# Delta rule of a hybrid decoder trunk: keys' product with the state made in the top level's step, decay differences ahead of the exponentials, the solved values' input made per head

## The chip, the cores and the metric

The kernel runs on one core of one Trainium2 chip. The metric is the device time of one execution in microseconds. Three timed runs of the kernel before lie between 2595.2 and 2598.63 us, with a median of 2596.51 us.

## The reference

One inference step of a small decoder trunk with two layers, for a prompt group (1024 tokens) and a sample group (8 sequences of one token), all in 32-bit floats. The even layer has two mixers side by side: a gated DeltaNet with four heads of 128 and sliding-window attention. The odd layer has a gated linear attention. Each layer ends with an MLP with a squared ReLU. The change touches the gated DeltaNet of the prompt alone. The reference states it by chunks (the kernel takes chunks of 128 tokens, which gives the same result):

```python
G = jnp.cumsum(gi, -1)
decay = jnp.exp(jnp.where(tri_incl, G[..., :, None] - G[..., None, :], -jnp.inf))
kb = ki * bi[..., None]
M = jnp.einsum('bhid,bhjd->bhij', kb, ki) * decay * tri_strict
T = lax.linalg.triangular_solve(eye + M, ...)            # the inverse of eye + M
eG = jnp.exp(G)[..., None]
u = T @ (vi * bi[..., None])
w = T @ (kb * eG)
v_new = u - w @ S
attn = jnp.einsum('bhid,bhjd->bhij', qi, ki) * decay
o = (qi * eG) @ S + attn @ v_new
g_last = G[..., -1]
S = S * jnp.exp(g_last)[..., None, None] + jnp.einsum(
    'bhcd,bhce->bhde', ki * jnp.exp(g_last[..., None] - G)[..., None], v_new)
```

Here bi is the write strength (beta) and gi the log decay. The kernel uses that u - w @ S is T @ (beta * v - (beta * eG) * (k @ S)), so it needs one product of the keys with the state and one with the inverse.

## The kernel before

**Dense work.** The projections, the output projections and the MLP are one long list of tiles. A tile is a block of 1024 x 128 weights against the 512 (first half of the prompt) or 520 (second half with the samples) columns of activations. It has eight k, and each k is three matmuls (high and low parts of weights and activations, line 650), one slot. Around a tile, ScalarE makes `w_hi` of the next weights (line 540), VectorE makes `w_lo` (line 564) and takes the finished product out of PSUM, and for the tiles that feed the short convolution VectorE runs its taps in the slots 2 to 5 (lines 935 to 947).

**Mixers woven in.** The function `weave` runs on every engine alike. It goes through the dense list and, between slots, lets the current mixer phase make a step (a `yield` of its generator). The phase's `paces` say how many slots lie between this step and the next. So the order of instructions on each engine is fixed by hand: dense slots, a mixer step, dense slots again. TensorE waits in that order whenever a step's input isn't there.

**The delta rule.** `Delta` handles four chunks of the first half between dense projection tiles, and four chunks of the second half between output and MLP tiles. The names in the profile carry `delta_a` and `delta_b`. The steps of a chunk on TensorE are:

- the gates' columns are turned and the decay and beta rows spread over the partitions of PSUM banks 4 to 7 (lines 1321 and 1328);
- the products of keys with keys (`kk`), keys with queries (`qk`), and the transposes of keys and values (lines 1312, 1336, 1339). The first waits for ScalarE's `bb` and VectorE's `rest`;
- six levels of a block-wise inversion, each with an X product (`level`) and a Y product (`growth`). The last level joins the two halves of 64 rows: X at line 1387, Y at line 1415, whose result VectorE copies into the transposed inverse as `t6` (line 1552);
- keys times state (`ks`, line 1312), of which VectorE makes `past` (line 1557) and `left` (line 1559), the input of the solution;
- the solved values (`v`, line 1312, which waits for `left`), then the outputs and the state's increment (lines 1356, 1357 and 1312).

At a chunk's start ScalarE copies the gates' columns out (`cols`, line 1428) and takes the exponentials `ecols`, `egb` and `bb` (lines 1429 to 1431); VectorE waits for them, makes `beg` (line 1486), the four differences of decays (`diff`, line 1490), `el` (1493) and `rest` (1494); ScalarE takes the exponentials of the differences and of `rest` (lines 1433 and 1435). A table load of ScalarE has the line of the activation that needs it. The buffer `bb` is called `past_part` in the profile, `vb` is `v_beta`, `dec` is `decay`, `qeg` is `decay_cols`, `tt` is `inv_t`.

Semaphore counts follow the order of the names in the three `marks` lists, and a wait names a mark. The paces of a chunk are `[3, 4, 2] + [2, 2] * 6 + [1, 1, 2]`, 37 slots, in the first half, and `[6, 8, 4] + [4, 2] * 6 + [2, 2, 4]`, 62 slots, in the second.

Of the kernel before, what the change touches and what calls it, by code (L numbers as in the profile page):

```python
# [8 lines left out]
ALU = mybir.AluOpType  # L9
# [4 lines left out]
P = 128  # L14
# [6 lines left out]
HEADS = 4  # L21
# [12 lines left out]
LEVELS = 7  # L34
# [1219 lines left out]
class Delta(Phase):  # L1254
# [3 lines left out]
    def __init__(self, c, half, area):  # L1258
# [14 lines left out]
        self.T = c.marks("delta_by_tensor", "cols g beta kk qk kn vn " + " ".join(f"x{n} y{n}" for n in levels)  # L1273
                         + " ks v o d")
        self.S = c.marks("delta_by_scalar", "cols ecols egb bb dec rest " + " ".join(f"x{n}" for n in range(1, TOP))
                         + " x5 diagonal x6 v o")
        self.V = c.marks("delta_by_vector", "beg diff el rest decb mt blocks part0 t0 n0 parts att kdc vb "
                         + " ".join(f"inv{n}" if n != 3 else "qeg inv3" for n in range(1, TOP)) + " first0 first1 t5 t6 past left s")
        self.cleared = c.sem(f"delta_{half.name}_cleared")
        if half is FIRST:  # L1280
            block = [3, 4, 2] + [2, 2] * (LEVELS - 1) + [1, 1, 2]
        else:
            block = [6, 8, 4] + [4, 2] * (LEVELS - 1) + [2, 2, 4]
# [17 lines left out]
    def tensor(self, pe):  # L1301
# [13 lines left out]
        for b in half.blocks:  # L1315
# [27 lines left out]
            for level in range(1, LEVELS):  # L1343
                self.level(pe, b, level, did)
                yield
                self.growth(pe, b, level, did)
                yield
            products(A, k, self.state).then_inc(*did("ks"))
            yield
            pe.wait_ge(V.sem, V.at(b, "left"))  # L1350
# [68 lines left out]
    def scalar(self, act):  # L1419
# [4 lines left out]
        for b in half.blocks:  # L1424
# [3 lines left out]
            a(self.cols[:], cols, ACT.Copy).then_inc(*did("cols"))  # L1428
            a(self.ecols[:], cols, ACT.Exp).then_inc(*did("ecols"))
            a(self.qeg[:], c.ps[:, 4:8, 0:P], ACT.Exp).then_inc(*did("egb"))  # L1430
            a(self.bb[:], c.ps[:, 4:8, P:2 * P], ACT.Exp).then_inc(*did("bb"))
            act.wait_ge(V.sem, V.at(b, "diff"))
            a(self.dec[:], self.dec[:], ACT.Exp).then_inc(*did("dec"))
            act.wait_ge(V.sem, V.at(b, "rest"))
# [23 lines left out]
            yield  # L1458
# [7 lines left out]
    def vector(self, dve):  # L1466
# [16 lines left out]
        for b in half.blocks:  # L1483
            did, at = Turn(self.V, b), self.V
            dve.wait_ge(S.sem, S.at(b, "ecols"))
            v.tensor_tensor(self.beg[:], self.ecols[:, 0:HEADS], self.ecols[:, HEADS:2 * HEADS], ALU.mult
                            ).then_inc(*did("beg"))
            dve.wait_ge(S.sem, S.at(b, "bb"))
# [3 lines left out]
            last.then_inc(*did("diff"))  # L1492
            v.tensor_copy(self.el[:], self.qeg[:, :, P - 1]).then_inc(*did("el"))
            v.tensor_tensor(self.rest[:], c.ps[:, 4:8, P - 1], self.cols[:, 0:HEADS], ALU.subtract).then_inc(*did("rest"))
# [30 lines left out]
            for level in range(1, LEVELS):  # L1525
# [5 lines left out]
                if level == 3:  # L1531
                    v.tensor_tensor(self.qeg[:], proj[:, T_Q:T_Q + HEADS, half.tokens(b)], self.qeg[:], ALU.mult
                                    ).then_inc(*did("qeg"))
                yield
# [20 lines left out]
            dve.wait_ge(T.sem, T.at(b, "ks"))  # L1555
# [1713 lines left out]
```

## Time and profile before

| what | value |
|---|---|
| median of three runs | 2596.51 us |
| the profiled execution's own time | 2597.32 us |
| its span, first to last instruction | 2595.6 us |
| TensorE busy | 2552.2 us (98%) |
| VectorE busy | 1373.5 us (53%) |
| ScalarE busy | 1001.1 us (39%) |
| GpSimd busy | 283.7 us (11%) |
| mean granted clock of TensorE | 0.996 |
| HBM traffic | 103 GB/s over the span |

The time is that of TensorE nearly everywhere. The page's chain of work that ended last is 92% TensorE, 80% of it the dense line 650. What is not TensorE's work is its waiting: the difference between span and busy time. The views used below name the engine, the line, the output and the inputs of each instruction, its start and duration in microseconds, and in square brackets how long its engine sat idle before it and what released it. A "PE MATMUL ... x16" merges sixteen pieces of matmuls in a row; a 32-bit product of one head is two pieces.

### The profile page before, as it was taken

To read this page: it belongs to the slowest core of one execution; us is meant where nothing else is said; L and a number is where in the kernel's file an instruction comes from. 1 tells how busy PE (TensorE), PEld (TensorE's weight loads), DVE (VectorE), ACT (ScalarE), POOL (GpSimd) and SP (SyncE) were. 2 spreads that over 40 slices of the span, in tenths; PEclk is the share of its full clock that TensorE was granted. 3 is DMA by queue.
4 is the path that set the end of the run, shared out by engine and by line. 5 is a ranking of instruction groups with operands and counts; after the bars stand their busy time and mean duration, and the time that the engine had idled before them with its cause. 6 is when DMAs were issued, how large, how long until landed. Compare 5 with 4: busy or idle time off the path is not lost.

```text
span 2595.6 us, 49434 instructions
## 1 busy us (share of the span) xinstructions
PE 2552.2 (98%) x21576; PEld 2246.0 (87%) x21576; DVE 1373.5 (53%) x2119; ACT 1001.1 (39%) x1504; POOL 283.7 (11%) x287
## 2 busy tenths in 40 slices
PE   8999999999999999999999999999999999999998
PEld 6678897777778778899999999988877789999998
DVE  5656656555365674465544355466455445433444
ACT  4334266423254451453333242344343234422332
POOL 0210003000000120242200020233101002000001
PEclk9999999999999999999999999999999999999999
DMA  7535342222342443222223334322254434333332
GB/s 230 155 99 181 91 127 88 73 66 70 101 114 73 116 142 97 75 75 82 75 82 96 90 103 137 87 77 75 81 163 130 127 92 122 90 90 92 97 90 82
DMA packets 435487, 268.43 MB, mean 103 GB/s; under 512 B 12550, under 2 KB 421629, under 8 KB 434752
## 3 DMA queue, kind: packets, MB, share of 16 engines
q1 hardware_dynamic: 435272, 265.27, 35.2%
q8 instruction: 171, 2.80, 0.5%
q14 instruction: 44, 0.36, 0.1%
HBM read 232.91 MB, written 33.16 MB: 103 GB/s over the span
## 4 chain that ended last, share of the span: by engine, by line
PE 92%; DVE 3%; ACT 2%; issue 1%; DMA 0%; POOL 0%; SPq 0%; DVEq 0%; ACTq 0%; POOLq 0%
PE ps L650 80%; PE ps L1312 1%; PE ps L2669 1%; PE ps L2668 1%; PE ps L2672 1%; PE ps L2650 1%; PE ps L1858 1%; ACT w_hi L540 1%; PE ps L1875 1%; PE ps L1847 0%; PE ps L1405 0%; PE ps L1381 0%; DVE w_lo L564 0%; PE ps L1407 0%; PE ps L1356 0%
## 5 line engine op out<-in xcount | busy, mean ns | idle before, releaser
L540 ACT ACTIVATE w_hi<-w_raw 128x1024 fp32r<-128x1024 f32 x384 | 406.7, 1059 | 1155.6 <-PE ps L650 1143.7
L650 PE MATMUL ps<-act_hi,w_hi 128*128 128x260 f32 (+1 forms) x2688 | 737.9, 329 | 3.1 <-DVE w_lo L564 1.1
L650 PE MATMUL ps<-act_hi,w_lo 128*128 128x260 f32 (+1 forms) x2688 | 715.4, 321 | 0.0
L650 PE MATMUL ps<-act_lo,w_hi 128*128 128x260 f32 (+1 forms) x2688 | 713.6, 320 | 0.0
L564 DVE TENSOR_TENSOR w_lo<-w_raw,w_hi 128x1024 fp32r<-128x1024 f32 x361 | 443.4, 1228 | 143.3 <-ACT w_hi L540 141.0
L650 PEld LDWEIGHTS ps<-act_hi,w_hi 128*128 128x128 f32 x2688 | 444.6, 188 | 58.8 <-issue 15.6
L650 PEld LDWEIGHTS ps<-act_hi,w_lo 128*128 128x128 f32 x2688 | 444.9, 188 | 40.5
L650 PEld LDWEIGHTS ps<-act_lo,w_hi 128*128 128x128 f32 x2688 | 444.8, 188 | 35.9 <-issue 1.0
L882 DVE TENSOR_TENSOR x<-x,ps 128x512 f32<-128x512 f32 (+1 forms) x160 | 110.4, 690 | 343.4 <-PE ps L650 343.1
L650 PE MATMUL ps<-op_hi_b,w_hi 128*128 128x260 f32 x1280 | 260.3, 285 | 2.5 <-DVE op_lo_b L859 2.5
L650 PE MATMUL ps<-op_hi_a,w_hi 128*128 128x512 f32 x640 | 260.9, 408 | 0.8 <-DVE op_lo_a L859 0.8
L650 PE MATMUL ps<-op_hi_b,w_lo 128*128 128x260 f32 x1280 | 258.5, 284 | 0.0
L650 PE MATMUL ps<-op_lo_b,w_hi 128*128 128x260 f32 x1280 | 258.0, 283 | 0.0
L650 PE MATMUL ps<-op_hi_a,w_lo 128*128 128x512 f32 x640 | 253.3, 396 | 0.0
L650 PE MATMUL ps<-op_lo_a,w_hi 128*128 128x512 f32 x640 | 252.8, 395 | 0.0
L886 DVE SCALAR_TENSOR_TENSOR hidden<-ps,rb 128x520 f32<-128x520 f32 (+1 forms) x128 | 88.8, 694 | 253.1 <-PE ps L650 237.5
L650 PEld LDWEIGHTS ps<-op_hi_b,w_hi 128*128 128x128 f32 x1280 | 198.2, 189 | 3.7 <-DVE op_lo_b L859 2.7
L650 PEld LDWEIGHTS ps<-op_hi_b,w_lo 128*128 128x128 f32 x1280 | 198.0, 189 | 0.0
L650 PEld LDWEIGHTS ps<-op_lo_b,w_hi 128*128 128x128 f32 x1280 | 197.4, 189 | 0.0
L650 PEld LDWEIGHTS ps<-op_hi_a,w_hi 128*128 128x128 f32 x640 | 120.8, 189 | 34.2 <-issue 5.5
L650 PEld LDWEIGHTS ps<-op_hi_a,w_lo 128*128 128x128 f32 x640 | 120.7, 189 | 28.3
L650 PEld LDWEIGHTS ps<-op_lo_a,w_hi 128*128 128x128 f32 x640 | 120.9, 189 | 25.0
(582 smaller groups left out, 2471.8 us busy)
## 6 DMA issues: line engine op xcount, KB each, us to landing
w_raw<-mlp_w_up SPq DMA_DIRECT2D x128, 512.0 KB, 4.2
w_raw<-mlp_w_down SPq DMA_DIRECT2D x128, 512.0 KB, 3.8
w_raw<-gla_w_in SPq DMA_DIRECT2D x48, 512.0 KB, 3.9
w_raw<-even_w_in SPq DMA_DIRECT2D x44, 512.0 KB, 4.5
lo_store<-w_lo SPq DMA_DIRECT2D x23, 512.0 KB, 5.2
w_lo<-lo_store SPq DMA_DIRECT2D x23, 512.0 KB, 3.4
w_raw<-even_w_out SPq DMA_DIRECT2D x16, 512.0 KB, 4.2
w_raw<-gla_w_out SPq DMA_DIRECT2D x16, 512.0 KB, 3.9
```

The costliest lines, as they stand in the source:

```text
L540: c.nc.scalar.activation(c.w_hi[:, slot], c.w_raw[:, slot], ACT.Copy).then_inc(c.hi_done, 1)
L564: ops.tensor_tensor(c.w_lo[:, slot], c.w_raw[:, slot], c.w_hi[:, slot].bitcast(F32), ALU.subtract).then_inc(c.lo_done, 1)
L650: last = t.matmul(c.ps[:, bank + i, 0:half.width], w[:, slot, k, :], x[:, k, half.cols(i)], start=(k == 0 and n == 0), stop=(k == KT - 1 a ...
L882: v.tensor_tensor(x, x, product, ALU.add).then_inc(c.evac_done, 1)
L886: v.scalar_tensor_tensor(out=half.folded(c.h[:, tile.t % 2, 0:n]), in0=product, scalar=0.0, in1=rb, op0=ALU.max, op1=ALU.mult).then_inc(c. ...
L1312: last = t.matmul(out[:, h], left[:, h], right[:, h], start=True, stop=True)
L1858: last = t.matmul(c.ps[rows, 4, (h // 2) * P:(h // 2 + 1) * P], self.vn[:, slot if a else 1 - slot, kv * HD:(kv + 1) * HD], self.pt[h // 4 ...
L1875: last = t.matmul(c.ps[:, bank, at + a * P:at + (a + 1) * P], proj[rows, T_SQ + h // 2, tok], self.kx[rows, slot if a else 1 - slot, swapped],
L2650: last = t.matmul(heads(out[:, 0:2 * BLK])[blk, h], w[:, h, blk], late, start=True, stop=True)
L2668: t.matmul(out, self.state[:, h, j * P:(j + 1) * P], self.qeg[:, h], start=True, stop=False)
L2669: last = t.matmul(out, self.vn[:, i], self.att[:, h], start=False, stop=True)
L2672: last = t.matmul(c.ps[:, 6 + h // 2, (h % 2) * GDV:(h % 2 + 1) * GDV], self.kdn[:, h], self.vn[:, 2 * h:2 * h + 2], start=True, stop=True)
```

## The change

It has three parts.

1. At a chunk's start VectorE makes the differences and `rest` from `cols` alone, ahead of the exponentials, and ScalarE waits for `rest` between `cols` and `ecols` instead of for `diff` and `rest` later. `beg` moves behind them and gets a minus sign, and `el` waits for `egb`.
2. The keys' product with the state is issued in the top level's step, behind its X product. The step that held it goes: one slot less per chunk in the first half, two in the second, and one yield less in the lists of ScalarE and VectorE.
3. VectorE makes the solved values' input in the top level's step, in place of `past` and `left` of 512 columns each: four operations of 128 columns, one a head, (product) x (`beg`) + (`vb`). TensorE's solved-values product now waits for `t6`, which comes behind `left` on VectorE.

```diff
--- before.py
+++ after.py
@@ -1270,17 +1270,17 @@
         self.rest = area("chunk_rest", [P, HEADS])
         self.beg, self.el = area("beta_decay", [P, HEADS]), area("chunk_decay", [P, HEADS])
         levels = range(1, LEVELS)
-        self.T = c.marks("delta_by_tensor", "cols g beta kk qk kn vn " + " ".join(f"x{n} y{n}" for n in levels)
-                         + " ks v o d")
+        self.T = c.marks("delta_by_tensor", "cols g beta kk qk kn vn " + " ".join(f"x{n} y{n}" for n in levels[:-1])
+                         + f" x{LEVELS - 1} ks y{LEVELS - 1} v o d")
         self.S = c.marks("delta_by_scalar", "cols ecols egb bb dec rest " + " ".join(f"x{n}" for n in range(1, TOP))
                          + " x5 diagonal x6 v o")
-        self.V = c.marks("delta_by_vector", "beg diff el rest decb mt blocks part0 t0 n0 parts att kdc vb "
-                         + " ".join(f"inv{n}" if n != 3 else "qeg inv3" for n in range(1, TOP)) + " first0 first1 t5 t6 past left s")
+        self.V = c.marks("delta_by_vector", "diff rest beg el decb mt blocks part0 t0 n0 parts att kdc vb "
+                         + " ".join(f"inv{n}" if n != 3 else "qeg inv3" for n in range(1, TOP)) + " first0 first1 t5 left t6 s")
         self.cleared = c.sem(f"delta_{half.name}_cleared")
         if half is FIRST:
-            block = [3, 4, 2] + [2, 2] * (LEVELS - 1) + [1, 1, 2]
+            block = [3, 4, 2] + [2, 2] * (LEVELS - 1) + [1, 2]
         else:
-            block = [6, 8, 4] + [4, 2] * (LEVELS - 1) + [2, 2, 4]
+            block = [6, 8, 4] + [4, 2] * (LEVELS - 1) + [2, 4]
         self.paces = block * len(half.blocks)
 
     def over(self, eng):
@@ -1342,12 +1342,12 @@
             yield
             for level in range(1, LEVELS):
                 self.level(pe, b, level, did)
+                if level == LEVELS - 1:
+                    products(A, k, self.state).then_inc(*did("ks"))
                 yield
                 self.growth(pe, b, level, did)
                 yield
-            products(A, k, self.state).then_inc(*did("ks"))
-            yield
-            pe.wait_ge(V.sem, V.at(b, "left"))
+            pe.wait_ge(V.sem, V.at(b, "t6"))
             products(B, self.tt, self.vb).then_inc(*did("v"))
             yield
             pe.wait_ge(S.sem, S.at(b, "v"))
@@ -1426,12 +1426,11 @@
             act.wait_ge(T.sem, T.at(b, "beta"))
             cols = c.ps[:, 4, 2 * P:2 * P + 2 * HEADS]
             a(self.cols[:], cols, ACT.Copy).then_inc(*did("cols"))
+            act.wait_ge(V.sem, V.at(b, "rest"))
             a(self.ecols[:], cols, ACT.Exp).then_inc(*did("ecols"))
             a(self.qeg[:], c.ps[:, 4:8, 0:P], ACT.Exp).then_inc(*did("egb"))
             a(self.bb[:], c.ps[:, 4:8, P:2 * P], ACT.Exp).then_inc(*did("bb"))
-            act.wait_ge(V.sem, V.at(b, "diff"))
             a(self.dec[:], self.dec[:], ACT.Exp).then_inc(*did("dec"))
-            act.wait_ge(V.sem, V.at(b, "rest"))
             a(self.rest[:], self.rest[:], ACT.Exp).then_inc(*did("rest"))
             yield
             yield
@@ -1455,7 +1454,6 @@
                     last.then_inc(*did("diagonal"))
                 yield
                 yield
-            yield
             act.wait_ge(T.sem, T.at(b, "v"))
             a(self.vnw[:], B, ACT.Copy).then_inc(*did("v"))
             yield
@@ -1482,16 +1480,17 @@
         flat = [P, HEADS, BLK]
         for b in half.blocks:
             did, at = Turn(self.V, b), self.V
-            dve.wait_ge(S.sem, S.at(b, "ecols"))
-            v.tensor_tensor(self.beg[:], self.ecols[:, 0:HEADS], self.ecols[:, HEADS:2 * HEADS], ALU.mult
-                            ).then_inc(*did("beg"))
-            dve.wait_ge(S.sem, S.at(b, "bb"))
+            dve.wait_ge(S.sem, S.at(b, "cols"))
             for h in range(HEADS):
                 last = v.scalar_tensor_tensor(out=self.dec[:, h], in0=c.ps[:, 4 + h, 0:P], scalar=self.cols[:, h:h + 1],
                                               in1=c.causal[:], op0=ALU.subtract, op1=ALU.add)
             last.then_inc(*did("diff"))
+            v.tensor_tensor(self.rest[:], c.ps[:, 4:8, P - 1], self.cols[:, 0:HEADS], ALU.subtract).then_inc(*did("rest"))
+            dve.wait_ge(S.sem, S.at(b, "ecols"))
+            v.scalar_tensor_tensor(out=self.beg[:], in0=self.ecols[:, 0:HEADS], scalar=-1.0,
+                                   in1=self.ecols[:, HEADS:2 * HEADS], op0=ALU.mult, op1=ALU.mult).then_inc(*did("beg"))
+            dve.wait_ge(S.sem, S.at(b, "egb"))
             v.tensor_copy(self.el[:], self.qeg[:, :, P - 1]).then_inc(*did("el"))
-            v.tensor_tensor(self.rest[:], c.ps[:, 4:8, P - 1], self.cols[:, 0:HEADS], ALU.subtract).then_inc(*did("rest"))
             yield
             dve.wait_ge(S.sem, S.at(b, "dec"))
             v.scalar_tensor_tensor(out=self.bb[:], in0=self.dec[:], scalar=-1.0, in1=self.bb[:], op0=ALU.mult,
@@ -1531,6 +1530,13 @@
                 if level == 3:
                     v.tensor_tensor(self.qeg[:], proj[:, T_Q:T_Q + HEADS, half.tokens(b)], self.qeg[:], ALU.mult
                                     ).then_inc(*did("qeg"))
+                if level == LEVELS - 1:
+                    dve.wait_ge(T.sem, T.at(b, "ks"))
+                    dve.wait_ge(at.sem, at.at(b, "vb"))
+                    for h in range(HEADS):
+                        last = v.scalar_tensor_tensor(out=self.vb[:, h], in0=A[:, h], scalar=self.beg[:, h:h + 1],
+                                                      in1=self.vb[:, h], op0=ALU.mult, op1=ALU.add)
+                    last.then_inc(*did("left"))
                 yield
                 if level == TOP:
                     dve.wait_ge(at.sem, at.at(b, f"inv{level - 1}"))
@@ -1552,12 +1558,6 @@
                     v.tensor_copy(self.tt[early, :, late], Y[early, 0:HEADS * RUN].rearrange("p (h n) -> p h n", h=HEADS)
                                   ).then_inc(*did("t6"))
                 yield
-            dve.wait_ge(T.sem, T.at(b, "ks"))
-            dve.wait_ge(at.sem, at.at(b, "vb"))
-            v.tensor_tensor(self.past[:], A, per_head(self.beg[:]), ALU.mult).then_inc(*did("past"))
-            dve.wait_ge(at.sem, at.at(b, "past"))
-            v.tensor_tensor(self.vb[:], self.vb[:], self.past[:], ALU.subtract).then_inc(*did("left"))
-            yield
             yield
             dve.wait_ge(T.sem, T.at(b, "d"))
             if b:
```

## Rows read from the trace of the kernel before

**Rows 1.** The head of the page: span, and busy time of each engine
```profile
span 2595.6 us, 49434 instructions
PE 2552.2 (98%) x21576; PEld 2246.0 (87%) x21576; DVE 1373.5 (53%) x2119; ACT 1001.1 (39%) x1504; POOL 283.7 (11%) x287
```

**Rows 2.** TensorE's waits: line, what it waited for, us in total, times, longest
```profile
PE ps L1312 <- DVE delta_a_chunk_rest L1494: 4.8, 4, 1.8
PE ps L1312 <- DVE delta_a_v_beta L1559: 3.2, 4, 0.8
```

**Rows 3.** Groups by line: busy us, mean ns of one, idle time before them
```profile
L1312 PE MATMUL ps<-proj_b 128*128 128x128 f32 x64 | 7.8, 275 | 0.0
...
L1312 PE MATMUL ps<-delta_b_v_beta,delta_b_inv_t 128*128 128x128 f32 x32 | 4.6, 288 | 0.5
...
L564 DVE TENSOR_TENSOR w_lo<-w_raw,w_hi 128x1024 fp32r<-128x1024 f32 x361 | 443.4, 1228 | 143.3 <-ACT w_hi L540 141.0
```

**Rows 4.** In order of time: the first chunk's end (start us, us, engine line)
```profile
167.35 0.39 PE L650 MATMUL ps<-act_lo,w_hi 128*128 128x512 f32 x1
167.57 0.40 PE L650 MATMUL ps<-act_hi,w_lo 128*128 128x512 f32 x1
167.90 0.67 PE L1415 MATMUL ps<-delta_a_inv_t,delta_a_x_top 64*64 64x64 f32 x8
...
168.61 0.42 DVE L1552 COPY delta_a_inv_t<-ps 64x256 f32<-64x256 f32 x1 [2.36 <-PE ps L1415]
...
170.00 1.05 PE L1312 MATMUL ps<-delta_state,proj_a 128*128 128x128 f32 x8
...
172.57 1.16 PE L1312 MATMUL ps<-delta_a_v_beta,delta_a_inv_t 128*128 128x128 f32 x8 [0.81 <-DVE delta_a_v_beta L1559]
```

**Rows 5.** In order of time: the second chunk's start, without a table load
```profile
179.53 0.18 ACT L1428 ACTIVATE delta_a_cols<-ps 128x8 f32<-128x8 f32 x1 [2.44 <-PE ps L1328]
179.61 0.17 ACT L1429 ACTIVATE delta_a_exp_cols<-ps 128x8 f32<-128x8 f32 x1
...
180.14 0.62 ACT L1431 ACTIVATE delta_a_past_part<-ps 128x512 f32<-128x512 f32 x1
...
180.80 1.13 DVE L1490 SCALAR_TENSOR_TENSOR delta_a_decay<-ps,delta_a_cols,causal 128x128 f32<-128x128 f32 x4 [0.82 <-ACT delta_a_past_part L1431]
...
181.91 0.15 DVE L1494 TENSOR_TENSOR delta_a_chunk_rest<-ps,delta_a_cols 128x4 f32<-128x4 f32 x1
...
182.21 2.02 PE L1312 MATMUL ps<-proj_a 128*128 128x128 f32 x16 [0.47 <-DVE delta_a_chunk_rest L1494]
```

**Rows 6.** In order of time: the third chunk's start, with a table load
```profile
226.39 1.28 ACT L1429 ACT_TABLE_LOAD   x1
...
227.68 0.18 ACT L1429 ACTIVATE delta_a_exp_cols<-ps 128x8 f32<-128x8 f32 x1
...
230.28 1.91 PE L1312 MATMUL ps<-proj_a 128*128 128x128 f32 x15 [1.82 <-DVE delta_a_chunk_rest L1494]
```

**Rows 7.** In order of time: the load of the unit factors' logarithm, second group
```profile
123.96 1.28 ACT L1171 ACT_TABLE_LOAD   x1 [5.87 <-PE ps L1118]
```

**Rows 8.** In order of time: the first chunk's start, VectorE making block masks
```profile
132.75 0.18 ACT L1428 ACTIVATE delta_a_cols<-ps 128x8 f32<-128x8 f32 x1 [4.33 <-PE ps L1328]
...
133.84 0.17 DVE L1478 COPY block_eye<-ident 32x32 f32<-32x32 f32 x1
...
135.53 2.02 PE L1312 MATMUL ps<-proj_a 128*128 128x128 f32 x16 [0.67 <-DVE delta_a_chunk_rest L1494]
```

**Rows 9.** In order of time: the fourth chunk's start, amid convolution work
```profile
272.68 0.18 ACT L1428 ACTIVATE delta_a_cols<-ps 128x8 f32<-128x8 f32 x1 [2.48 <-PE ps L1328]
...
273.12 0.22 DVE L947 SCALAR_TENSOR_TENSOR proj_b<-buf_cols,vcols,proj_b 128x8 f32<-128x8 f32 x1
...
276.77 3.42 PE L1312 MATMUL ps<-proj_a 128*128 128x128 f32 x16 [1.84 <-DVE delta_a_chunk_rest L1494]
```

**Rows 10.** A window of four us: busy us (x) of PE, PEld, DVE, ACT, POOL, then PEclk
```profile
276.00:280.00 4.00, 3.23 (x17) 3.26 (x18) 3.30 (x12) 1.67 (x3) 0.00 (x0) 0.64 0.35 111
```

## Prediction, made before the changed kernel ran

> **What bounds the kernel now.** I read the head of the page first: the profiled execution spans 2595.6 us and TensorE is busy for 2552.2 us of it, at nearly full granted clock [rows 1]. So 43.4 us of idle time is all that a change of waits can win in the whole program, and since this change takes no multiplication away from TensorE, what it can win is the part of those 43.4 us that lies in the delta rule. The second view is the list of TensorE's waits. The two rows that this change touches are the wait ahead of the keys' Gram product (line 1312, released by VectorE's `rest`, line 1494: 4.8 us in 4 times) and the wait ahead of the solved values (line 1312, released by `left`, line 1559: 3.2 us in 4 times) [rows 2]. Both are waits of the first half alone, where a delta step gets one to four slots of dense work behind it. In the second half the paces are about double, and the rows by line leave 0.5 us of idle time there, ahead of the solved values' product, and none ahead of the Gram product [rows 3]. The third view is the order of time around one chunk of each kind: a chunk's start without a table load (second chunk), with one (third), with VectorE late (first and fourth), and a chunk's end.
>
> A slot is one k of a dense tile, three matmuls at 0.23 us start to start, so 0.69 us of cover [rows 4]. The forecast is: stalls before, plus or minus what each edit does to them.
>
> **The start of a chunk, without a table load.** Before: ScalarE copies `cols`, then takes three exponentials (`ecols`, `egb`, `bb`), VectorE waits for the last, makes four differences, `el` and `rest`, and TensorE goes. In the second chunk `cols` ends at 179.71, `bb` at 180.76, the differences start at 180.80, `rest` ends at 182.06, the Gram product starts at 182.21 [rows 5]: 2.50 us from the end of `cols`. After: VectorE starts 0.04 behind `cols`, needs the same 1.26 us less 0.07 for `el`, which now stands behind, hands to ScalarE in 0.04, ScalarE needs 1.15 us from the start of `ecols` to the end of `bb`, and TensorE starts 0.15 behind it: 2.57 us. TensorE waits for `bb` as before. The two pieces were in line and stay in line with their order turned, so this edit costs 0.1 us, from one more hand-over. Queued behind ScalarE's new wait for `rest` are all its exponentials and the next dense `w_hi`; before, the same queue stood for 1.19 us ahead of `dec`, so it is moved, not lengthened.
>
> **With a table load.** In the third and fourth chunks ScalarE loads the Exp table between `cols` and `ecols`: load at 226.39 for 1.28 us, `ecols` at 227.68, Gram product at 230.28 after 1.82 us of idle time [rows 6]. If the load ran beside the four differences, 1.2 us would be won in each. The new wait stands ahead of `ecols`, and the question is on which side of it the load falls. The trace has the same form elsewhere: in the unit factors (line 1171) a wait on TensorE stands directly ahead of an activation that needs another table, and the load sat idle for 5.87 us until TensorE released it [rows 7]. So I take the load to stay behind the wait, and the chain to be differences, load, exponentials: again the old sum, plus 0.1 us. Bounds: minus 1.2 us each if the load goes first, plus 0.1 if not. The Trainium skill, page "ScalarE: Activation LUTs", section "What ACT_TABLE_LOAD costs", puts a switch at about 1283 ns for the load and some 1380 ns of drain; the trace agrees with the first and shows no drain (1.28 us, the activation follows at once). By the page's total the idle time of the third chunk would have been 1.4 us longer than it was, so it enters no sum.
>
> **VectorE late at the start.** What VectorE still has to do when `cols` is ready now adds directly, where before it hid behind ScalarE's 1.05 us of exponentials (2.4 with a load). In the first chunk VectorE builds the block masks until 134.01 while `cols` ended at 132.93: plus 1.1 us, and the Gram product moves from 135.53 to about 136.6 [rows 8]. In the fourth, convolution work ran to 273.34 against `cols` at 272.86: plus 0.5 us [rows 9]. Chunks now take 36 slots instead of 37, so the fourth starts three slots earlier against the tiles and will meet other dense work; by these two rows a backlog costs 0 to 1.1 us, and I keep 0.5. Sum for the four starts of the first half: 1.1 + 0.1 + 0.1 + 0.5 = plus 1.8 us, with bounds minus 0.6 (both loads hidden, no more than the 0.5 of backlog) to plus 3.7 (a backlog of 1.1 in three of the four, and 0.1 for each hand-over). In the second half six slots cover the Gram product and no wait ended there; chain and backlog of 3.7 us stay under them: 0.
>
> **The end of a chunk.** Before: one step with the keys' product with the state (170.00), one slot, then the solved values' product, which waited for two whole-tile VectorE operations in line, `past` and `left`, so that TensorE sat 0.81 us until 172.57 [rows 4]; the three others are of the same size [rows 2]. After: that product is made right behind the top level's X product, four one-head operations make `left` (priced by the four differences of the same form: 1.13 us [rows 5]), and the two slots, the Y product and two more slots (0.69 x 4 + 0.67 = 3.4 us) cover it. What is late next is `t6`, the copy of the top block: Y product over at 168.57, copy from 168.61 to 169.03, and the solved values' product is due two slots behind, near 170.0 [rows 4]. Slack 1.0 us; a dense split of 1.23 us [rows 3] queued between eats it. So minus 3.2 us, plus 0.2 us for splits that fall there (bounds 0 to 0.8, the whole wait as it was in one chunk of four). In the second half the 0.5 us goes: minus 0.5.
>
> **One step fewer.** Each entry of a mixer step costs: the start-to-start time into line 1415 is 0.33 us where dense matmuls have 0.23 [rows 4]. The merged step saves one entry in each of 8 chunks: 8 x 0.1 = minus 0.8 us. The trace has no row for a 64-row product followed by a 128-row one inside a step; bounds 0 and minus 1.6 (entry and exit). The slot taken from each chunk brings what follows forward by 4 slots in the first half and 8 more in the second; no work goes with it, but each later step meets other dense work: plus or minus 1 us, middle 0.
>
> **Clock.** In the fourth chunk the granted clock is 0.64 over the four microseconds around the Gram product, which took 3.42 us there [rows 10, 9]: 1.4 us is lost to 2.9 us at the lower of the two levels (1.2 GHz). The third chunk's idle time was as long (1.82 against 1.84) and its product of 15 records took 1.91 [rows 6]. So I can't say which stall of this size brings a fall, and since the stalls at the starts stay, I count 0, bounds minus 1.4 and plus 1.4. The Trainium skill, page "TensorE: Matmul & The Clock Gate", Part 1, says that activity releases the throttle and idleness brings it back; by that the fall would go only with the stall, which is again 0 here.
>
> **Sum.** Against the profiled run's own 2597.3 us: 1.8 - 3.2 + 0.2 - 0.5 - 0.8 = minus 2.5 us. That run was 0.8 us above the median of the three timed ones, 2596.5; on the median the forecast is 2594.0 us.
>
> **Rivals.**
> 1. The table load does go ahead of the wait, the stalls of the third and fourth chunk fall from 1.8 to about 0.6 us, and with the last the clock's fall goes. For it: the load needs nothing that `rest` makes. Against it: the row of line 1171. It gives minus 2.5 - 2.4 - 1.4 = minus 6.3, 2590.2 us.
> 2. The end's wait comes back: `t6` stands behind `left` and dense work and is late by the old 0.8 in every chunk. For it: VectorE is the only engine for both. Against: 1.0 us of slack. Then the sum is 1.8 - 0.5 - 0.8 = plus 0.5, 2597.0 us.
> 3. Slower: VectorE's backlog at the starts. The second to fourth chunks now meet other dense work; if a split (1.23 us [rows 3]) and a convolution's remainder as in the fourth (0.5 us) stand ahead of the differences in each, that is 1.7 x 3 = 5.1 us where the forecast counts 0.5: plus 4.6. TensorE then stands still for 2 us and more in each, and if the clock falls each time as it did in the fourth, 1.4 x 3 = plus 4.2. The sum is minus 2.5 + 4.6 + 4.2 = plus 6.3, 2602.8 us. It ends on the slower side from a backlog of about 1.0 us in each of the three, without any fall. Against it: before, the backlogs of these three were 0, 0 and 0.5.
>
> **How the numbers follow.** Forecast 0.58 (own range 2591.5 to 2597), first rival 0.12, second 0.21, third 0.05; 0.04 for other shifts. The range that holds eight in ten reaches to the first rival's time and a little past the second's: 2590.0 to 2599.0. A measurement of this kernel can tell some 0.2% from no change, 5.2 us, so faster means under 2591.3 and slower over 2601.7: faster 0.16 (the first rival and the forecast's low tail), same 0.79, slower 0.05.
>
> **What would show it.** In the changed profile: the row of waits on `left` gone and at most some tenths on `t6`; the waits ahead of the Gram product at about 1.7, 0.5, 1.9 and 2.3 us, now released by ScalarE's `bb` (line 1431 before); each Exp load of a third and fourth chunk starting after `rest` ends. Loads that start right behind `cols` prove the first rival. It would be wrong altogether if TensorE's idle time rose outside the delta rule, in the window or finish phases that come earlier now.

## The result, and the profile after the change

The changed kernel takes 2601.28 us (median of 20 runs, 2598.67 to 2604.6) against 2596.82 us for the kernel before (20 runs, 2594.35 to 2600.69). The ratio is 1.0016, with a 95% interval of 1.0010 to 1.0022: slower by 4.2 us. That is less than the 0.2% that the forecast called no change, but it is clear of zero, on the other side than the forecast's minus 2.5, and outside its range of 2590.0 to 2599.0.

The head of the page answers to [rows 1]. The profiled execution took 2600.45 us.

```profile
span 2598.7 us, 49449 instructions
PE 2551.1 (98%) x21576; PEld 2246.3 (86%) x21576; DVE 1375.6 (53%) x2135; ACT 1001.1 (39%) x1504; POOL 284.1 (11%) x287
```

TensorE's idle time grew from 43.4 to 47.6 us, with the same number of matmuls. TensorE's waits in the whole span answer to [rows 2]:

```profile
...
PE ps L1312 <- ACT delta_a_past_part L1432: 2.9, 4, 1.6
PE ps L1847 <- DVE window_a_scores L1986: 2.7, 2, 2.4
...
PE ps L1657 <- DMA ds_states<-state_dn: 2.5, 1, 2.5
PE ps L1133 <- ACT gates_b_unit_factor L1173: 2.1, 1, 2.1
PE ps L650 <- ACT rb L684: 1.8, 2, 0.9
PE ps L2134 <- DVE ws_scores L2215: 1.7, 1, 1.7
PE ps L2305 <- ACT finish_a_factor L2333: 1.6, 1, 1.6
```

Two things stand in this list. The delta rule's own waits went down further than forecast: the one ahead of the Gram products from 4.8 to 2.9 us, the one on `left` from 3.2 us to no row at all. And six waits are new or larger that have no line of the change in them: the window's softmax (line 1847), the sample states (1657), the second half's gates (1133 from `gates_b`), a norm's scale (650 from `rb`), the sample window (2134) and the first finish (2305).

The third chunk's start, with a table load, answers to [rows 6]. Lines moved with the change: 1428 is `cols`, 1430 `ecols`, 1432 `bb`, 1485 the differences, 1488 `rest`.

```profile
223.81 0.18 ACT L1428 ACTIVATE delta_a_cols<-ps 128x8 f32<-128x8 f32 x1 [2.49 <-PE ps L1328]
224.01 1.28 ACT L1430 ACT_TABLE_LOAD   x1
224.02 1.13 DVE L1485 SCALAR_TENSOR_TENSOR delta_a_decay<-ps,delta_a_cols,causal 128x128 f32<-128x128 f32 x4 [0.48 <-ACT delta_a_cols L1428]
...
225.30 0.18 ACT L1430 ACTIVATE delta_a_exp_cols<-ps 128x8 f32<-128x8 f32 x1
...
226.51 2.05 PE L1312 MATMUL ps<-proj_a 128*128 128x128 f32 x16 [0.46 <-ACT delta_a_past_part L1432]
```

The load starts right behind `cols`, beside the differences, although the wait for `rest` is written ahead of the activation that needs it. The wait went from 1.82 to 0.46 us. The fourth chunk is alike (0.42 us in place of 1.84) and has no fall of the clock. The first chunk answers to [rows 8], as foreseen: VectorE makes its masks until 133.95, then come the differences, and the Gram product starts at 136.42 after 1.62 us.

```profile
133.99 1.12 DVE L1485 SCALAR_TENSOR_TENSOR delta_a_decay<-ps,delta_a_cols,causal 128x128 f32<-128x128 f32 x4
...
136.42 2.05 PE L1312 MATMUL ps<-proj_a 128*128 128x128 f32 x16 [1.62 <-ACT delta_a_past_part L1432]
```

The first chunk's end answers to [rows 4]:

```profile
167.83 1.16 PE L1312 MATMUL ps<-delta_state,proj_a 128*128 128x128 f32 x8
...
169.03 1.13 DVE L1537 SCALAR_TENSOR_TENSOR delta_a_v_beta<-ps,delta_a_beta_decay,delta_a_v_beta 128x128 f32<-128x128 f32 x4 [1.24 <-PE ps L1312]
...
171.02 0.42 DVE L1558 COPY delta_a_inv_t<-ps 64x256 f32<-64x256 f32 x1 [0.87 <-PE ps L1415]
...
172.42 1.05 PE L1312 MATMUL ps<-delta_a_v_beta,delta_a_inv_t 128*128 128x128 f32 x8
```

`left` is ready at 170.16, `t6` at 171.44, a microsecond ahead of the product that needs it; TensorE doesn't wait.

So the stage that was changed got faster and the program got slower. What the rest of the program saw of the change is one thing: in every chunk a step is gone, so the later phases begin four slots earlier behind the first half's chunks and up to twelve behind the second's.

### The profile page after: what moved, and what is told of

The parts are those of the page before. It is cut to its first block, busy times and chain, and to the rows that moved or that the text cites. A ratio compares the mean times of both kernels' runs of the same rounds, so it can differ in the third digit from the quotient of the medians.

```text
span 2598.7 us, 49449 instructions
## 1 busy us (share of the span) xinstructions
PE 2551.1 (98%) x21576; PEld 2246.3 (86%) x21576; DVE 1375.6 (53%) x2135; ACT 1001.1 (39%) x1504; POOL 284.1 (11%) x287
## 4 chain that ended last, share of the span: by engine, by line
PE 83%; ACT 2%; DVE 2%; DMA 1%; issue 1%; SPq 0%; DVEq 0%; ACTq 0%
PE ps L650 74%; PE ps L1312 1%; PE ps L2669 1%; PE ps L2668 1%; PE ps L2672 1%; PE ps L2650 1%; ACT w_hi L540 1%; PE ps L1847 1%; DMA ds_states<-state_dn 0%; PE ps L1858 0%; PE ps L1875 0%; DVE w_lo L564 0%; ACT window_a_scores L1953 0%; PE ps L1381 0%; PE ps L1405 0%
```

## Experiments

Two theories. **Places:** the later phases are woven between dense slots at fixed distances; moved by a few slots they meet other work on ScalarE and VectorE, and that makes the new waits. **Operations:** the new order of the delta rule's own instructions costs wherever it stands. Each ratio is to the kernel before on the same chip; the times in us of the change worked out from it are (ratio - 1) x 2597. The intervals reach 1.6 to 3.6 us to either side.

| kernel | median us | ratio to before, 95% interval | us |
|---|---|---|---|
| changed kernel | 2601.28 | 1.0016 (1.0010 to 1.0022) | +4 |
| e1 slots back, both halves | 2587.32 | 0.9963 (0.9950 to 0.9975) | -10 |
| e2 start only | 2593.14 | 0.9986 (0.9977 to 0.9994) | -4 |
| e3 end only | 2604.51 | 1.0030 (1.0020 to 1.0040) | +8 |
| e4 shift only | 2611.60 | 1.0057 (1.0044 to 1.0070) | +15 |
| e5 slots back, first half | 2585.69 | 0.9958 (0.9945 to 0.9972) | -11 |
| e6 slots back, second half | 2601.07 | 1.0015 (1.0006 to 1.0024) | +4 |
| e7 freed slot at a chunk's start | 2585.95 | 0.9957 (0.9945 to 0.9970) | -11 |
| e8 load behind a wait | 2589.55 | 0.9971 (0.9961 to 0.9981) | -8 |
| e9 pause before the window | 2587.86 | 0.9962 (0.9950 to 0.9974) | -10 |
| e10 pause behind the window | 2590.05 | 0.9973 (0.9963 to 0.9982) | -7 |
| e11 e7's start, second half short | 2584.95 | 0.9950 (0.9938 to 0.9962) | -13 |
| e12 pause behind the first finish | 2593.13 | 0.9986 (0.9977 to 0.9995) | -4 |

**e1: all operations of the change, the slots given back.**

```diff
-            block = [3, 4, 2] + [2, 2] * (LEVELS - 1) + [1, 2]
+            block = [3, 4, 2] + [2, 2] * (LEVELS - 1) + [2, 2]
-            block = [6, 8, 4] + [4, 2] * (LEVELS - 1) + [2, 4]
+            block = [6, 8, 4] + [4, 2] * (LEVELS - 1) + [4, 4]
```

> The changed kernel with the freed slots given back to the top level's Y step: 37 slots a chunk in the first half and 62 in the second, as before the change, so every phase behind the delta rule sits where it sat. Theory P (places): the loss of the change comes from the later phases (window, finish, second gates, sample states) meeting other dense work; then this kernel keeps the delta rule's gains (wait ahead of the Gram product 4.8 to 2.9 us, wait on the solution's input 3.2 to 0, clock's fall in the fourth chunk 1.4) and loses none elsewhere: about 6 us under the kernel before, near 2591. Rival O (operations): the new order on VectorE and ScalarE costs by itself wherever it stands; then the time stays near the changed kernel's, some 4 us over the kernel before.

The number that was changed is the pace behind the solved values' product. So the slot stands between that product and the outputs, and not behind the top level's Y step, as the expectations of e1 and e7 say; every later step has its old place all the same.

Measured: 2587.32 us, 14 us under the changed kernel by one number in each of two lists of paces, and 10 under the kernel before. The head of its page:

```profile
span 2583.2 us, 49450 instructions
PE 2545.9 (99%) x21576; PEld 2242.9 (87%) x21576; DVE 1372.6 (53%) x2135; ACT 1001.4 (39%) x1504; POOL 283.8 (11%) x287
```

and its waits between 300 and 480 us, where the window, the first finish and the second gates lie:

```profile
PE ps L1133 <- DVE proj_b L1212: 0.9, 1, 0.9
PE ps L1847 <- DVE window_a_scores L2013: 0.7, 1, 0.7
...
```

The 2.4, 1.6 and 2.1 us are gone. Places stands; operations alone falls. The gain is larger than the 6 us that places had forecast: in these single executions idle time is 6.1 us less than before the change (43.4 to 37.3), near the 5.1 that was expected of the two waits, but TensorE's busy time is also 6.3 us less (2552.2 to 2545.9) for the same matmuls. Part of that is the clock: between the first gates and the end of the program the kernel before has three falls that this execution has not, here the window of ten us of the kernel before in which each lies (the third number from the end is the granted clock):

```profile
270.00:280.00 10.00, 8.15 (x69) 7.72 (x68) 6.92 (x23) 4.48 (x9) 0.00 (x0) 0.86 0.22 64
...
690.00:700.00 10.00, 10.00 (x52) 8.31 (x50) 4.64 (x17) 1.77 (x3) 0.00 (x0) 0.85 0.64 176
...
1320.00:1330.00 10.00, 8.93 (x61) 8.93 (x62) 3.57 (x5) 1.63 (x2) 0.00 (x0) 0.83 0.36 107
```

In these rows 0.14 x 10 = 1.4, 0.15 x 10 = 1.5 and 0.17 x 10 = 1.7 us of full-speed work are lost, 4.6 of the 6.3. The other 1.7 us of busy time were not separated.

Only the first of these falls lies in the delta rule. How much the clock takes in general can be estimated from all runs, each of which has its span and mean granted clock on record: (1 - clock) x span, averaged over 5 to 20 runs of each kernel. (One step in the last place of a clock is 2.6 us, so single runs say little here.) It is 10.6 us for the kernel before (mean span 2595.4), 11.3 for the changed kernel (2599.4) and 7.8 for e1 (2585.3). By this estimate some 3.5 of the 14 us between the changed kernel and e1 are the clock's, and the rest is time at full clock.

**e4: nothing but the shift.** The old kernel with as many slots as the changed one; the slots are taken where nothing waits on them.

```diff
-            block = [3, 4, 2] + [2, 2] * (LEVELS - 1) + [1, 1, 2]
+            block = [3, 4, 2] + [2, 2] * (LEVELS - 2) + [2, 1] + [1, 1, 2]
-            block = [6, 8, 4] + [4, 2] * (LEVELS - 1) + [2, 2, 4]
+            block = [6, 8, 4] + [4, 2] * (LEVELS - 2) + [2, 2] + [2, 2, 4]
```

> The kernel before with nothing but shorter paces: one slot less per chunk in the first half (behind the top level's Y step) and two less in the second (behind its X step), so 36 and 60 slots as in the changed kernel, all operations as before. Theory P: the whole loss without the gain, 8 to 10 us over the kernel before, with waits in the window phase, the first finish, the second gates and on the sample states as in the changed kernel. Rival O: within 1 us of the kernel before.

Measured: 2611.60 us, 15 us over the kernel before, more than the 8 to 10 us expected. Its waits hold both lists, the old ones of the delta rule and the new ones elsewhere:

```profile
PE ps L1312 <- DVE delta_a_chunk_rest L1494: 4.8, 4, 1.9
PE ps L1312 <- DVE delta_a_v_beta L1559: 3.2, 4, 0.8
PE ps L1657 <- DMA ds_states<-state_dn: 3.1, 1, 3.1
PE ps L1847 <- DVE window_a_scores L1986: 2.7, 2, 2.4
...
PE ps L1133 <- ACT gates_b_unit_factor L1173: 2.1, 1, 2.1
PE ps L2134 <- DVE ws_scores L2215: 2.1, 1, 2.1
...
PE ps L2305 <- ACT finish_a_factor L2333: 1.6, 1, 1.6
```

Idle time is 9.6 us more than in the kernel before (43.4 to 53.0). Much of the rest lies in the clock, which by the estimate above takes 15.7 us in e4's runs against 10.6. Windows of the same execution, at the window phase, the second gates and the sample window:

```profile
340.00:350.00 10.00, 10.00 (x83) 9.69 (x82) 3.22 (x6) 8.26 (x23) 0.00 (x0) 0.87 0.40 112
430.00:440.00 10.00, 7.90 (x31) 5.77 (x31) 5.21 (x6) 4.89 (x7) 1.81 (x1) 0.83 0.19 58
...
900.00:910.00 10.00, 7.93 (x58) 5.87 (x58) 6.19 (x6) 3.70 (x6) 0.00 (x0) 0.83 0.21 63
```

Each costs 1.3 to 1.7 us on top of the stall before it (in the first the stall of 2.4 us ends just ahead of the window). So a new stall of 2 us can cost 3.5, but it need not. In the profiled execution of the changed kernel the gates' stall is as long and the clock stays at full, and so it does at its window stall:

```profile
420.00:430.00 10.00, 7.90 (x38) 5.91 (x37) 5.74 (x7) 6.89 (x9) 2.65 (x3) 1.00 0.18 54
```

What decides whether a stall of this size brings a fall stays open. With e1 this is the same statement from both sides: the shift alone is plus 15, the operations alone minus 10, together plus 4, within the intervals.

**e2 and e3: the two parts apart.** e2 is the kernel before with the new start only, paces as before:

```diff
+            act.wait_ge(V.sem, V.at(b, "rest"))
             a(self.ecols[:], cols, ACT.Exp).then_inc(*did("ecols"))
...
-            act.wait_ge(V.sem, V.at(b, "diff"))
             a(self.dec[:], self.dec[:], ACT.Exp).then_inc(*did("dec"))
-            act.wait_ge(V.sem, V.at(b, "rest"))
...
-            dve.wait_ge(S.sem, S.at(b, "ecols"))
...
-            dve.wait_ge(S.sem, S.at(b, "bb"))
+            dve.wait_ge(S.sem, S.at(b, "cols"))
```

> The kernel before with the first part of the change alone (differences and rest ahead of the exponentials, ScalarE waits between cols and ecols), paces as before. Theory P: 1.9 us less waiting ahead of the Gram products and perhaps the clock's fall of the fourth chunk, 1.4: 2 to 3.3 us under the kernel before, since nothing moves. Rival O: no gain or a loss, 2597 or more. In the trace the Exp loads of the third and fourth chunk start right behind cols.

Measured: 2593.14 us, minus 3.6 us by the ratio, a little more than the 2 to 3.3 expected. Its waits ahead of the Gram products are 3.0 us in place of 4.8, the 3.2 us on `left` are as they were. The row of the first:

```profile
PE ps L1312 <- ACT delta_a_past_part L1432: 3.0, 4, 1.4
```

The waits are 1.8 us of the 3.6; the estimate of what the clock takes falls from 10.6 to 8.0 us, so the clock's share is by this estimate at least as large as theirs.

e3 is the changed kernel with this part undone.

> The changed kernel with its first part undone: the old start of a chunk, the merged step, the per-head operations and the shorter paces. Theory P: the waits of the later phases appear as in the changed kernel, the wait ahead of the Gram product is back at about 4.8 us in the first half: 2 to 3 us over the changed kernel, 6 to 7 us over the kernel before. Rival O, with the start as the costly part: under the kernel before by about 3 us.

Measured: 2604.51 us, 3 us over the changed kernel, as places said; the wait ahead of the Gram products is 4.1 us in 3 times. Both differences agree on the start's worth: 3.6 us with the old places, 3.6 with the new ones (1.0030 - 1.0016), the first known to about 2 us and the second to 3. The end is worth what is left between e2 and e1, about 6 us, known to 4.

**e8: on which side of a wait a table load falls.** e1 with a second wait ahead of the first exponential:

```diff
+            act.wait_ge(V.sem, V.at(b, "diff"))
             act.wait_ge(V.sem, V.at(b, "rest"))
             a(self.ecols[:], cols, ACT.Exp).then_inc(*did("ecols"))
```

> As the kernel with all slots back, but ScalarE waits twice between cols and ecols, for diff and for rest, so that the table load of a third and fourth chunk carries a wait of its own, as the load of the unit factors did. If it is the second wait that keeps a load back, the Exp loads of the third and fourth chunk start only when the differences are done, and the waits ahead of their Gram products grow by about 1.1 us each: 2 to 4 us slower than the kernel with all slots back (the clock may fall once more), 2589 to 2591. If the load runs ahead all the same, no difference, 2587.

Measured: 2589.55 us, 2 us over e1 with overlapping intervals, so the time alone shows nothing; on which side the load falls is read from the trace. The third chunk's start:

```profile
224.35 0.18 ACT L1428 ACTIVATE delta_a_cols<-ps 128x8 f32<-128x8 f32 x1 [0.35 <-PE ps L1328]
...
225.83 1.28 ACT L1431 ACT_TABLE_LOAD   x1 [1.31 <-DVE delta_a_chunk_rest L1489]
...
228.33 2.05 PE L1312 MATMUL ps<-proj_a 128*128 128x128 f32 x16 [1.71 <-ACT delta_a_past_part L1433]
```

and the row of TensorE's waits:

```profile
PE ps L1312 <- ACT delta_a_past_part L1433: 6.0, 4, 2.1
```

With two waits ScalarE sits idle for 1.31 us ahead of the load until `rest` is there (1.67 us in the fourth chunk), and the waits ahead of the Gram products double, from 3.0 to 6.0 us, though `diff` is done before `rest` and the second wait asks for nothing new. With one wait the load goes ahead. The row that the forecast relied on [rows 7] is of the form with two waits: that activation has two waits ahead of it, for `wide3` and for `sum1`. In the whole kernel before, apart from the program's first load, only the loads of this line's second group sit idle (5.87 us in the first half, 4.31 in the second). A norm's scale (line 684) has a single wait, and there the load runs ahead and the activation idles behind it:

```profile
25.87 1.28 ACT L684 ACT_TABLE_LOAD   x1
27.75 0.69 ACT L684 ACTIVATE rb<-ps,eps 128x512 f32<-128x512 f32 x1 [0.60 <-PE ps L506]
```

**e5 and e6: which half's slots.** e5 gives back the slot of the first half alone, e6 the two of the second alone.

```diff
 e5:
-            block = [3, 4, 2] + [2, 2] * (LEVELS - 1) + [1, 2]
+            block = [3, 4, 2] + [2, 2] * (LEVELS - 1) + [2, 2]
 e6:
-            block = [6, 8, 4] + [4, 2] * (LEVELS - 1) + [2, 4]
+            block = [6, 8, 4] + [4, 2] * (LEVELS - 1) + [4, 4]
```

> The changed kernel with the freed slot given back in the first half alone (37 slots a chunk, behind the top level's Y step), the second half at 60 slots. If the places cost and the two halves add up, the window, the first finish and the second gates wait as before the change, and only the phases behind the second half's chunks (sample states, sample window, second finish) keep the changed kernel's waits, up to 5 us of them: between the kernel with all slots back (2587) and 5 us more, 2589 to 2592. If the loss of the second half came from the first half's shift, it equals the kernel with all slots back.

> The changed kernel with the freed slots given back in the second half alone (36 and 62 slots). Places: the window's 2.7 us, the first finish's 1.6 us and the second gates' 2.1 us are there as in the changed kernel, and what lies behind the second half's chunks sits 4 slots early instead of 12: 6 to 9 us over the kernel with all slots back, 2593 to 2596.

Measured: 2585.69 and 2601.07 us. e5 came out as the second branch of its expectation, level with the kernel that has all slots back, and e6 missed. The whole loss comes with the first half's four slots; the second half's shorter chunks cost nothing. e6 was expected at 2593 to 2596 and is level with the changed kernel. Its waits on the sample states (2.0 us) and the sample window (1.7 us) stay, although its second half has the old number of slots:

```profile
PE ps L1657 <- DMA ds_states<-state_dn: 2.0, 1, 2.0
...
PE ps L2134 <- DVE ws_scores L2215: 1.7, 1, 1.7
```

The wait on the sample states needs care, because the transfer itself varies. e5, e9 and e12 have the same places from the second gates on, and their profiled executions wait nothing, 2.2 and 1.1 us there, with the transfer landing after 11.1, 12.3 and 11.2 us. So not all of this wait belongs to a place.

**e9, e10, e12: in which phase.** The changed kernel as it is, with one pause of four slots, put once ahead of the first window phase, once behind it, once behind the first finish:

```diff
 e9:
         self.paces = block * len(half.blocks)
+        if half is FIRST:
+            self.paces[-1] += 4
 e10:
-            self.paces = [1, 2, 3, 1, 3, 1, 1, 2, 1] * n + [1, 3, 1, 1]
+            self.paces = [1, 2, 3, 1, 3, 1, 1, 2, 1] * n + [1, 3, 1, 5]
 e12:
-        self.paces = [3] * 7 if turn == 0 else [8, 8, 6, 6, 6, 6, 6]
+        self.paces = [3] * 6 + [7] if turn == 0 else [8, 8, 6, 6, 6, 6, 6]
```

> The changed kernel with 36 and 60 slots a chunk as it is, and four more slots once, between the last chunk of the first half and the window phase. The chunks keep the changed kernel's places; window, first finish and second gates go back to the places of before. If the loss is made in those phases, this is level with the kernel that gives the first half's slots back, 2586 to 2588, and their waits are as before the change. If the chunks' own new places cost it, it stays near the changed kernel, 2600.

> The changed kernel with four more slots once behind the window phase of the first half: the window keeps the changed kernel's places, the first finish and the second gates go back to those of before. The window's wait of 2.4 us and a fall of the clock behind it (1.4 to 1.7 us) stay, the first finish's 1.6 us and the second gates' 2.1 go: 4 us over the kernel with the pause ahead of the window, 2590 to 2592. If the window's wait is only handed on, nearer 2600; if the window doesn't matter, 2587.

> The changed kernel with four more slots once behind the first half's finish phase: window and first finish keep the changed kernel's places, the second half's gates and all behind them go back. The pause behind the window gave 2590 us, the changed kernel takes 2601. If the first finish's own wait (1.6 us) is the next share, this takes about 2592 and the other 9 us belong to the second gates and what lies behind them; if a fall of the clock goes with the finish, up to 2594. If it is near 2600, the second half's places cost nothing and the finish makes the rest.

Measured: 2587.86, 2590.05 and 2593.13 us. One pause of four slots ahead of the window gives the whole loss back; the chunks' own new places cost nothing (e9 is level with e1). All three expectations held. Moved back phase by phase it shares the 14 us out: 3 for the window (0.9973 - 0.9962), 3 for the first finish (0.9986 - 0.9973), 8 for the second half's gates and all that starts from them (1.0016 - 0.9986). The first two shares are no larger than their uncertainty: the intervals of e9 and e10 overlap, and so do those of e10 and e12. The third is clear of both intervals. The profiled executions of e12 and of the changed kernel show what stands in it: the gates wait 2.1 us where they waited 0.9, a norm's scale 0.9 more, the sample window 1.7 where nothing was, and the sample states 2.5 against 1.1. That is 5.2 us of waits. How the 8 us split among these phases was not tried by runs of its own.

How a place makes a wait is plain in the first finish. The kernel before:

```profile
393.27 1.06 ACT L540 ACTIVATE w_hi<-w_raw 128x1024 fp32r<-128x1024 f32 x1 [0.86 <-PE ps L650]
...
394.35 1.28 ACT L2331 ACT_TABLE_LOAD   x1
...
395.27 1.06 PE L2290 MATMUL ps<-finish_a_squares,ones 128*32 128x512 f32 x8
...
400.77 1.14 PE L2305 MATMUL ps<-finish_a_factor,ident 32*128 32x512 f32 x8
```

and the changed one:

```profile
389.57 1.07 PE L2290 MATMUL ps<-finish_a_squares,ones 128*32 128x512 f32 x8
...
391.65 1.06 ACT L540 ACTIVATE w_hi<-w_raw 128x1024 fp32r<-128x1024 f32 x1 [3.82 <-PE ps L650]
...
392.73 1.28 ACT L2331 ACT_TABLE_LOAD   x1
...
396.71 1.14 PE L2305 MATMUL ps<-finish_a_factor,ident 32*128 32x512 f32 x8 [1.58 <-ACT finish_a_factor L2333]
```

Before, ScalarE had made the next `w_hi` and loaded the logarithm's table by the time the sums came. Now the sums are ready at 390.64, but ScalarE's queue holds the next tile's `w_hi` ahead of them, which waits until 391.65 for a dense tile to end; only then come two table loads and two activations, and TensorE waits 1.58 us. The same instructions stand in the same phase; a tile's boundary has moved between two of them.

**e7 and e11: the freed slot put where a wait is.** In the first half the slot goes behind a chunk's first step, where 3.0 us of waits are left; e7 keeps 62 slots in the second half, e11 keeps the change's 60.

```diff
-            block = [3, 4, 2] + [2, 2] * (LEVELS - 1) + [1, 2]
+            block = [4, 4, 2] + [2, 2] * (LEVELS - 1) + [1, 2]
```

> As the kernel with all slots back, but in the first half the freed slot stands behind a chunk's first step (paces 4, 4, 2 at the start) instead of behind the top level's Y step. The later phases keep their places. The waits ahead of the Gram products, 3.0 us in all there, fall by up to 0.7 us each to about 0.6 us in all, and the solved values' product has one slot of cover less, which 1.0 us of slack allows: about 2 us under the kernel with all slots back, 2585. If instead the inner steps' new places matter as much as the later phases', it is level or slower, 2587 to 2590.

> The changed kernel with the first half's freed slot behind a chunk's first step (4, 4, 2 and 1, 2 at the end: 37 slots) and the second half at 60 slots. Both runs that had one of these alone took about 2586 us and their waits lie in different phases, but most of the second half's lies in falls of the clock that came with either: 2584 to 2586.

Measured: 2585.95 and 2584.95 us. The waits ahead of the Gram products fall from 3.0 to 0.9 us, near the 0.6 expected, in e11 too:

```profile
PE ps L1312 <- ACT delta_a_past_part L1432: 0.9, 1, 0.9
```

In their place TensorE waits longer ahead of the inversion's small products (lines 1405 and 1407, put down to its own issue): 1.9 us in e7 and 3.0 in e11, against 1.3 in e1. Their medians are 1.4 and 2.4 us under e1's, but the intervals of e1, e5, e7 and e11 overlap, so no order among these four is shown. Any of them beats the kernel before, by 10 to 13 us (e11: 0.9950, interval 0.9938 to 0.9962), and the changed kernel by more.

## Why the prediction was wrong

The steps in their order.

- **What bounds the kernel.** Right that the change acts through TensorE's stalls, but incomplete: the 43.4 us were read as what a change of waits can win. It can also make new ones, and busy time isn't fixed either; between the profiled executions of the changed kernel and of e1 it moves by 5.2 us (2551.1 to 2545.9).
- **The start of a chunk without a load.** Plus 0.1 us forecast; the second chunk went from 0.47 to 0.44 us of wait. Right.
- **With a table load.** Wrong. "I take the load to stay behind the wait": it went ahead, and each of the two chunks won 1.4 us (1.82 to 0.46, 1.84 to 0.42). The row was read rightly, but as a rule for all waits; it is one for an activation with two. e8 shows both forms. The first rival had the mechanism, at 0.12.
- **VectorE late.** The first chunk's was right: forecast 136.6 and plus 1.1 us, measured 136.42, with 1.62 against 0.67 us of idle time. The fourth's 0.5 us didn't come. For the four starts the forecast was plus 1.8 us; the waits fell by 1.9 (4.8 to 2.9), and e2 measures minus 3.6 us in all. The sum was wrong in sign.
- **The end of a chunk.** Minus 3.2 and slack of 1.0 us for `t6`: right, `t6` is ready at 171.44 for a product at 172.42, and no wait on it is left. Together with the saved entry of a step the forecast had minus 4.3 us for this part; e2 to e1 gives about minus 6, of which the trace names 3.2. The clock takes as much in both by the estimate (8.0 and 7.8 us), so the rest isn't the clock's; it would be the saved entries and exits, sized at 0.8 us with a bound of 1.6, but no run separates them.
- **One step fewer.** This is the step that failed: "no work goes with it, but each later step meets other dense work: plus or minus 1 us, middle 0". It is plus 14 us (e1 against the changed kernel), plus 15 by itself (e4). Nothing was worked out behind that "plus or minus 1": no row of the later phases was read for it. Their small waits held only at the places where they stood, and four slots earlier they make new ones (2.4 us at the window, 2.1 at the second gates, 1.6 at the first finish). The last sentence of the forecast named the sign to look for, without a price or a rival of its own.
- **Clock.** Count 0, bounds of 1.4 both ways: mis-sized. The fourth chunk's fall went with its stall, as the first rival had it. But stalls in new places can bring falls as well, 1.3 to 1.7 us each, three in the profiled execution of e4 and none at the same stalls in that of the changed kernel. The Trainium skill ("TensorE: Matmul & The Clock Gate", Part 1) ties the fall to idleness; the e4 windows agree, each behind a stall, while the fall at 690 us in the kernel before has TensorE busy for the full 10 us.
- **Rivals.** Rival 1's premise was true, and once the places were kept the time came near its result of 2590 (e1: 2587); that is in part luck, since it had 2.4 us for the loads and sized the end at 4.3 where about 6 were measured. Rival 3 had the right side for a reason that didn't occur; VectorE's backlog cost 1 us, in the first chunk. The rival that was missing is the shift.

## What to carry to other kernels

Where work is interleaved by counting slots, shortening one phase moves every later one, and their waits are known only for where they stood. First give the freed slots back at once (one pause ahead of the next phase does) and measure that; it separates what the edit wins from what the shift costs, which here were minus 10 and plus 14. Then spend the freed slots where a wait is left.

## What was not expected of the hardware and the program

- In these traces a table load goes ahead of a wait if that wait is the only one in front of its activation, and stands behind it if there are two: it started 0.02 us behind `cols` with one, and after 1.31 us of idle time with two, the wait added being for something already done.
- A shift of four slots (2.8 us of dense work) in a program of 2597 us costs 14 us, more than five times the wait that it makes at the window (2.4 us). Some 3.5 us of that are the clock's by the estimate from all runs; in e4 it falls to the lower level behind three of the new stalls (0.83 to 0.87 over ten us each), in the changed kernel's profiled execution behind none of them.
- The second half's shift of eight slots more costs nothing by itself (e5 against e1), and giving it back wins nothing as long as the first half's stands (e6 against the changed kernel).
